# Key bias on VectorE, key work spread over the gate stage, and an earlier shift and cast

### What does this kernel compute?

```python
shift, scale, gate = adaln_params(c, w_mod, b_mod)         # silu(c) @ w_mod + b_mod, split in 3
shift_c, scale_c, gate_c = adaln_params(c_ctx, w_mod, b_mod)
h_ctx = rms_norm(ctx, norm_g) * (1.0 + scale_c) + shift_c
kc, vc = (k and v columns of h_ctx @ w_in);  kc = rms_norm(kc, k_norm_g)
h = rms_norm(x, norm_g) * (1.0 + scale) + shift
q, k, v, ga, b, cg, hh, gc = split_proj(h @ w_in)
q, k = axial_rope(rms_norm(q, q_norm_g)), axial_rope(rms_norm(k, k_norm_g))
attn = silu(ga) * softmax(q @ [kc, k].T / sqrt(128)) @ [vc, v]      # 8 query heads, 2 key heads
conv = silu(gc) * (b * short_conv(cg * hh, conv_w))                 # width 3
out = rms_norm(x + gate * (concat(attn, conv) @ w_out), final_norm_g)
```

### Which lines change?

The key bias is added on VectorE (k_bias), and bias_k lies in the buffer of gacc. Only keys 0 and 1 get bias, square and sum in the query stage; those of keys 2 to 7 are in gate steps 0 to 7, and the rotations of keys 2 to 7 in gate steps 8 to 13. The copy of the first 12 columns of the shift is emitted ahead of the last own block, the cast of an own block two blocks ahead of its use. The first 12 columns of own_mod(0) and own_mod(1) are emitted ahead of the last tile of the modulation, and ctx_shift ahead of the query steps; own_mod gives ScalarE a seventh of its 16 columns. Slots 3 and 5 are swapped, so hT0 takes the place of wsm0 and the query rotation tables (cosq, sinq) that of wsm1, and their load is emitted after the last tile of the modulation.

```diff
--- before.py
+++ after.py
@@ -323,7 +323,7 @@
     wkv2 = at("wkv2", [128, 16, 512], BF16, SL[2])
     xb = [at(f"xb{i}", [128, 16, 512], BF16, SL[s]) for i, s in enumerate((4, 3, 5))]
 
-    SQ = [SL[i] for i in (4, 3, 2, 1, 5, 0, 6, 7, 8)]
+    SQ = [SL[i] for i in (4, 5, 2, 1, 3, 0, 6, 7, 8)]
     hT = [at(f"hT{i}", [128, 16, 512], BF16, SQ[4 + i]) for i in range(2)]
     wkv = at("wkv", [128, 16, 512], BF16, SL[6])
     kraw = [at(f"kraw{t}", [128, 2, 4, 128], F32, SL[7] + 4096 * t) for t in range(8)]
@@ -344,12 +344,12 @@
     wo = [at(f"wo{i}", [128, 16, 512], BF16, SQ[s]) for i, s in enumerate((2, 3, 0, 5))]
     xo = [at(f"xo{i}", [128, D], F32, o) for i, o in enumerate((SQ[6], SQ[1], SQ[8], work0 + 12288, SQ[6] + 8192))]
 
-    sqk = [wk(f"sqk{i}", [128, 2, 4, 128], F32, o) for i, o in enumerate((8192, 12288))]
+    sqk = [wk(f"sqk{i}", [128, 2, 4, 128], F32, o) for i, o in enumerate((8192, 12288, 0))]
     t2k = wk("t2k", [128, 2, 4, 128], F32, 4096)
     tabk = [wk(f"tabk{i}", [128, 2, 512], F32, 8192 + 4096 * i) for i in range(2)]
     rotk = [wk(f"rotk{i}", [128, 2, 4, 128], BF16, 16384 + 2048 * i) for i in range(2)]
-    shiftb = [wk(f"shiftb{i}", [128, 16, 128], BF16, o) for i, o in enumerate((4096, 12288))]
-    bias_k = wk("bias_k", [128, 256], F32, 18432)
+    shiftb = [wk(f"shiftb{i}", [128, 16, 128], BF16, o) for i, o in enumerate((4096, 0))]
+    bias_k = gacc
     rstd_bc = [wk(f"rstd_bc{i}", [128, 128], F32, 8192 + 512 * i) for i in range(2)]
     rotq = [wk(f"rotq{i}", [128, 4, 128], BF16, 1024 * i) for i in range(4)]
     junkq = wk("junkq", [128, 128], BF16, 19456)[:]
@@ -464,11 +464,14 @@
         P.act(ssk_all[:, a:b], ssk_all[:, a:b], AF.Exp, scale=-0.5)
 
     def k_bias(t):
-        P.tt(G_, kraw[t][:], kraw[t][:],
+        P.tt(V_, kraw[t][:], kraw[t][:],
              bias_k[:].rearrange("p (h d) -> p h d", h=2).unsqueeze(2).broadcast_to([128, 2, 4, 128]), ALU.add)
 
-    def k_square(t, sq):
-        P.act(sq, kraw[t][:].rearrange("p h b d -> p (h b) d"), AF.Square)
+    def k_square(t, n):
+        P.act(sqk[n][:].rearrange("p h b d -> p (h b) d"), kraw[t][:].rearrange("p h b d -> p (h b) d"), AF.Square)
+
+    def k_total(t, n):
+        P.rsum(ssk[t], sqk[n][:].rearrange("p h b d -> p (h b) d"))
 
     def tab_load(t):
         P.dma("sync", f"tabk{t % 2}", tabk[t % 2][:], dr["tab"][t].rearrange("p (a n) -> p a n", a=2))
@@ -512,17 +515,23 @@
         P.settle("tabq")
 
 
-    def own_prep(j):
-        xs = x32[j // 2][:, :, (j % 2) * 128:(j % 2) * 128 + 128]
-        P.copy(ub[j % 2][:], xs)
-        P.act(sqx[j % 2][:], xs, AF.Square)
+    def own_half(j):
+        return x32[j // 2][:, :, (j % 2) * 128:(j % 2) * 128 + 128]
+
+    def own_cast(j):
+        P.copy(ub[j % 2][:], own_half(j))
+
+    def own_square(j):
+        P.act(sqx[j % 2][:], own_half(j), AF.Square)
 
     def own_block(j):
         t, blk = 6 + j // 4, j % 4
-        xs, sq, rbc = x32[j // 2][:, :, (j % 2) * 128:(j % 2) * 128 + 128], sqx[j % 2], rstd_bc[j % 2][:]
+        xs, sq, rbc = own_half(j), sqx[j % 2], rstd_bc[j % 2][:]
         kv = kv_mm(ub[j % 2][:], wkv2)
         if j < 7:
-            own_prep(j + 1)
+            own_square(j + 1)
+        if j < 6:
+            own_cast(j + 2)
         total = bank(3 + t % 2)[:, blk:blk + 1]
         x_sum(total, sq)
         for kc in range(KC):
@@ -532,10 +541,10 @@
         P.act(rbc, rbc, AF.Exp, scale=-0.5)
         P.tt(V_, xs, xs, rbc.unsqueeze(1).broadcast_to([128, 16, 128]), ALU.mult)
 
-    def own_mod(i):
+    def own_mod(i, a, b):
         x, h = x32[i][:], hT[i // 2][:, :, (i % 2) * 256:(i % 2) * 256 + 256]
-        for kc in range(KC):
-            if kc in (0, 2, 4, 6, 8, 10):
+        for kc in range(a, b):
+            if kc in (0, 2, 4, 6, 8, 10, 12):
                 P.act(h[:, kc, :], x[:, kc, :], AF.Identity, scale=gm[:, kc, 0:1], bias=m_sb[:, kc, 0:1])
             else:
                 P.ts(V_, h[:, kc, :], x[:, kc, :], gm[:, kc, 0:1], ALU.mult, m_sb[:, kc, 0:1], ALU.add)
@@ -561,8 +570,9 @@
 
     def ctx_shift():
         bk, bv = bank(6, 256), bank(6)[:, 256:512].rearrange("p (h d) -> p h d", h=2)
+        P.tt(V_, kcx[:], kcx[:], bk.rearrange("p (h d) -> p h d", h=2).unsqueeze(2).broadcast_to([128, 2, 2, 128]),
+             ALU.add)
         for blk in range(2):
-            P.tt(V_, kcx[:, :, blk, :], kcx[:, :, blk, :], bk.rearrange("p (h d) -> p h d", h=2), ALU.add)
             P.tt(V_, vcx[blk][:], vcx[blk][:], bv, ALU.add)
             P.tt(V_, V[:, blk, :, 0:128], vcx[blk][:], bias_v[:], ALU.subtract)
         P.act(t2k[:, :, 0:2, :], kcx[:], AF.Square)
@@ -591,9 +601,11 @@
     x_quarter(3)
     kv_other(4)
     load("wsm0", wsm[0], dr["w_mod"][0])
+    own_cast(0)
+    own_cast(1)
     kv_other(5)
     load("wsm1", wsm[1], dr["w_mod"][1])
-    own_prep(0)
+    own_square(0)
     own_block(0)
     mod_tile(wsm[0], 0, 5)
     load("wsm0", wsm[0], dr["w_mod"][2])
@@ -604,24 +616,23 @@
     for j in range(4, 7):
         own_block(j)
     mod_tile(wsm[0], 8, 5)
+    shift_copy(0, 12)
     own_block(7)
     load("wq0", wq[0], dr["w_in"][0])
+    own_mod(0, 0, 12)
+    shift_mm(0, 12)
+    own_mod(1, 0, 12)
+    mod_tile(wsm[1], 12, 5)
     tab_q()
-    shift_copy(0, 12)
-    shift_mm(0, 12)
-    mod_tile(wsm[1], 12, 5)
     shift_copy(12, 16)
+    own_mod(0, 12, 16)
     shift_mm(12, 16)
-    own_mod(0)
+    own_mod(1, 12, 16)
     P.copy(bias_k[:], bank(7, 256))
     P.copy(bias_v[:], bank(7)[:, 256:512].rearrange("p (h d) -> p h d", h=2))
-    for t in range(4):
-        k_bias(t)
-    own_mod(1)
-    own_mod(2)
+    own_mod(2, 0, 16)
     load("wq1", wq[1], dr["w_in"][1])
-    for t in range(4, 8):
-        k_bias(t)
+    ctx_shift()
 
     P.tt(V_, cosq[:], cosq[:], qg_sb.unsqueeze(1).broadcast_to([128, 8, 128]), ALU.mult)
     sv = sinq[:].rearrange("p c (a r j) -> p c a r j", r=2, j=32)
@@ -673,30 +684,28 @@
         pend.append(put)
 
 
-    square_at = {2: 0, 3: 1, 5: 2, 6: 3, 8: 4, 9: 5, 11: 6, 12: 7}
     for i in range(16):
         q_step(i)
         if i == 0:
-            own_mod(3)
+            own_mod(3, 0, 16)
             load("wga0", wga[0], dr["w_in"][3])
-        if i == 1:
-            ctx_shift()
-        if i == 2:
+        if i == 3:
             ctx_norm()
-        if i == 4:
+        if i == 5:
             halo()
-        if i == 6:
+        if i == 7:
             k_put(rotk[0], 2, 0, 6)
-        if i in square_at:
-            k_square(square_at[i], sqk[square_at[i] % 2][:].rearrange("p h b d -> p (h b) d"))
-        if i - 1 in square_at:
-            t = square_at[i - 1]
-            P.rsum(ssk[t], sqk[t % 2][:].rearrange("p h b d -> p (h b) d"))
+        if i in (7, 10):
+            k_bias(i // 8)
+        if i in (8, 11):
+            k_square(i // 9, i // 9)
+        if i in (9, 12):
+            k_total(i // 10, i // 10)
         if i == 13:
             tab_load(0)
             tab_load(1)
         if i == 14:
-            k_rstd(0, 64)
+            k_rstd(0, 16)
         if i == 7:
             load("wga1", wga[1], dr["w_in"][4])
 
@@ -723,15 +732,36 @@
             flush(1 - i)
         if i == 0:
             k_norm(0)
-        if i % 2 == 0:
-            t = i // 2
-            if t > 0:
+            k_rotate(0)
+            tab_load(2)
+        if i == 1:
+            k_norm(1)
+        if i == 2:
+            k_put(rotk[0], 4, CTX, 7)
+            k_rotate(1)
+            tab_load(3)
+        if i == 4:
+            k_put(rotk[1], 4, CTX + 512, 7)
+        if 2 <= i < 8:
+            k_total(i, 2)
+        if i < 6:
+            k_bias(2 + i)
+        if 1 <= i < 7:
+            k_square(1 + i, 2)
+        if i == 7:
+            k_rstd(16, 64)
+            k_norm(2)
+            k_norm(3)
+        if i >= 8 and i < 14:
+            t = i - 6
+            if t > 2:
                 k_put(rotk[(t - 1) % 2], 4, CTX + (t - 1) * 512, 7)
             k_rotate(t)
             if t + 2 < 8:
                 tab_load(t + 2)
-            if t < 7:
-                k_norm(t + 1)
+                k_norm(t + 2)
+        if i == 14:
+            k_put(rotk[0], 4, CTX + 6 * 512, 7)
         if i == 7:
             load("wcv1", wcv[1], dr["w_conv"][1].rearrange("p (k g n) -> p k g n", g=4, n=128))
     load("wgt", wgt, dr["w_gate"][0])
```

### What did one profiled run look like?

One profiled execution on the slowest core, in us unless ns is written; L12 is line 12 of the kernel. 1 busy time (PEld: TensorE's weight loads), 2 busy tenths in 40 slices (PEclk: granted clock), 3 DMA queues, 4 the chain that ended last, 5 costly groups with the idle time before them and its releaser, 6 DMA issues.

```text
span 1031.0 us, 18315 instructions; the slowest of 8 cores (1014.2 to 1031.0 us)
## 1 busy us (share of the span) xinstructions
PE 896.0 (87%) x7012; PEld 494.8 (48%) x7012; DVE 450.0 (44%) x732; ACT 528.5 (51%) x825; POOL 73.8 (7%) x70
## 2 busy tenths in 40 slices
PE   0007999997549989999999999999999999999996
PEld 0003444554224444444444444566666666666652
DVE  0002111365969876465666567555111112232235
ACT  0012676562438755100000001789999878888853
POOL 1000000000700000011111101200000000000002
PEclk9999999998868999999999999999999999999998
DMA  8999889997364447886666664662221702020125
GB/s 139 166 170 167 146 147 304 193 160 133 58 113 82 90 115 163 134 135 99 103 106 106 105 115 82 118 139 73 63 63 31 203 13 83 1 83 22 63 82 164
DMA packets 16645, 116.78 MB, mean 113 GB/s; under 512 B 1840, under 2 KB 1840, under 8 KB 9648
## 3 DMA queue, kind: packets, MB, share of 16 engines
q0 software_dynamic: 6624, 83.89, 46.7%
q1 hardware_dynamic: 9936, 31.73, 10.3%
HBM read 177.48 MB, written 12.58 MB: 184 GB/s over the span
## 4 chain that ended last, share of the span: by engine, by line
PE 75%; DMA 8%; DVE 7%; ACT 6%; issue 4%; ACTq 0%; DVEq 0%; POOL 0%; POOLq 0%
PE PS L173 74%; DMA wst<-w_mod 7%; ACT PT L192 3%; DVE hT L200 1%; ACT sqx L192 1%; DVE qn L195 1%; PE PS L176 1%; DVE t2q L195 1%; ACT junkq L192 0%; DVE ssk L215 0%; ACT rsx L192 0%; DVE ub L212 0%; DVE kraw L200 0%; DVE xo L195 0%; DMA cst<-cst 0%
## 5 line engine op out<-in xcount | busy, mean ns | idle before, releaser
L192 ACT ACTIVATE PT<-PS,smx 128x1024 bf16<-128x1024 f32 x272 | 294.9, 1113 | 53.4 <-PE PS L173 50.7
L173 PE MATMUL PS<-hT,wcv 128*128 128x512 bf16 x1024 | 230.6, 380 | 0.0
L173 PEld LDWEIGHTS PS<-V,PT 128*128 128x128 bf16 x2176 | 147.6, 99 | 65.1 <-issue 13.6
L173 PE MATMUL PS<-V,PT 128*128 128x130 bf16 x2176 | 169.9, 222 | 0.7 <-ACT PT L192 0.4
L173 PE MATMUL PS<-qT,KT 128*128 128x512 bf16 x544 | 165.8, 387 | 2.6 <-ACT PT L192 1.8
L173 PEld LDWEIGHTS PS<-hT,wcv 128*128 128x128 bf16 x1024 | 98.8, 98 | 118.7 <-issue 4.9
L173 PE MATMUL PS<-wkv,xb 128*128 128x512 bf16 x384 | 89.5, 387 | 0.0
L173 PE MATMUL PS<-wo,mixC 128*128 128x512 bf16 x256 | 78.3, 388 | 1.3 <-DVE mixA L195 1.3
L208 DVE SCALAR_TENSOR_TENSOR gacc<-wgt,s_f,gacc 128x256 f32<-128x256 bf16 x120 | 73.7, 614 | 12.6
L173 PEld LDWEIGHTS PS<-qT,KT 128*128 128x128 bf16 x544 | 50.2, 99 | 54.8 <-issue 15.7
L173 PE MATMUL PS<-s_bf,wst 128*128 128x2 bf16 x256 | 7.4, 165 | 78.1 <-DMA wst<-w_mod 78.1
(11 more groups left out here) (138 smaller groups left out, 915.3 us busy)
## 6 DMA issues: line engine op xcount, KB each, us to landing
wcv<-w_conv POOLq DMA_DIRECT2D x8, 2048.0 KB, 16.9
xb<-xT POOLq DMA_DIRECT2D x6, 2048.0 KB, 38.0
wst<-w_mod POOLq DMA_DIRECT2D x4, 2048.0 KB, 37.9
x<-xq POOLq DMA_DIRECT2D x4, 2048.0 KB, 26.4
wsm<-w_mod POOLq DMA_DIRECT2D x4, 2048.0 KB, 18.9
wgt<-w_gate POOLq DMA_DIRECT2D x8, 1024.0 KB, 16.0
wo<-w_out POOLq DMA_DIRECT2D x4, 2048.0 KB, 17.5
out<-xo SPq DMA_DIRECT2D x14, 512.0 KB, 3.4
```

Of the source, the lines that this page charges most:

```text
L173: self.op("tensor", lambda e: e.matmul(out, lhsT, rhs, start=start, stop=stop), [out], [lhsT, rhs], signal)
L192: self.op("scalar", lambda e: e.activation(out=out, in_=in_, func=func, **kw), outs, ins)
```

### How long did it take before?

| What | Value |
|---|---|
| Time, median of 3 runs (lowest, highest) | 1031.23 us (1031.16, 1031.57) |
| Profiled execution: time; span of the slowest core | 1032.58 us; 1031.0 us |
| TensorE matmul, busy over the span | 896.0 us, 87% |
| VectorE, ScalarE, GpSimd busy | 450.0, 528.5, 73.8 us |
| TensorE busy from 240 to 310 us; from 310 to 340 us | 38.3 of 70 us; 30 of 30 us |
| Granted clock, 280 to 290 us and 300 to 310 us | 0.55, 0.50 |
| First query weights (wq): issue; median landing of a wq load | 239.07 us; 16.9 us later |
| First query matmul; first gate matmul; first convolution matmul | 257.23; 348.67; 415.25 us |
| Landing of a load of the key rotation table: median; longest | 4.6; 17.1 us |
| Last gate-stage rotation ends; gate sum starts, after its weights landed | 413.55; 424.50 us |

### What happened to the run time?

Run time went down by 2.5%.

The changed kernel takes 1005.02 us (1004.03 to 1006.63, 4 runs) against 1031.4 us for the kernel before (4 runs): the ratio is 0.9746, 95% interval 0.9722 to 0.9769. It is 26.4 us faster, inside the forecast range of 999 to 1017 us and 2 us under the forecast. Executions of the same kernel fall into a fast and a slower state, in which the cores of one die show a lower granted clock: the times in this document are medians of the fast ones, and the profiled execution before lies just inside the slower one (cores 4 to 7 at a clock of 0.966 and 1029.6 us, cores 0 to 3 at 0.977 and 1019.2 us, medians).

The account below looks back on a forecast made before the run. TensorE was taken to wait for vector work between the stages: 30.3 us of waits and about 6 us of slow clock, 36 in all. 36 - 3 - 3 - 9 + 3 = 24 us gained: predicted 1007 us, range 999 to 1017.

Parts of the forecast that it names:

- GpSimd beside VectorE: Before the query steps: GpSimd's key bias slows VectorE, a t2q pair taking 4.25 us beside it against 0.76 us alone.
- Both query stalls go: TensorE's waits of 13.1 us for rotated queries and 11.1 us for the third query step mostly vanish.
- The start of the query stage: Query weights land late, so it starts only about 3 us earlier; roughly 3 us of shift gain becomes that wait.
- The lower clock: About 6 us of matmuls that ran at the lower granted clock after idle stretches are regained.
- ScalarE's context rstd: In the query stage, at step 3, it still waits for VectorE, costing 2 to 3 us.
- The gate stage gives time back: Gate stage: 9 us lost to rotations, a first wait and table loads, 3 us regained from an old wait.
- bunched rotations: Six rotations in gate steps 8 to 13, 5.0 us each against 3.9 us a step: about 1.1 us wait a step.
- an old wait that goes: The 3.0 us wait before the first gate transposes disappears.
- The first wait for a late key: Gate stage: TensorE waits some 3 us for the first of the six rotations.
- late table loads: Gate stage: a table load beside a weight load, 17.1 us at the longest, may add 2 us.
- The convolution: Convolution stage only shifts; in the losing case late gate sum weights help stall it, ending at about 1036 us.

Follow-up runs that it names:

- The key part alone: Kernel before, with key bias on VectorE, two keys in the query stage, six in the gate stage, rotations bunched: 1016.23 us, ratio 0.9888.
- the front part alone: Changed kernel with key work and context shift as before; early shift copy, casts, swapped slots and early modulation remain: 1015.54 us, ratio 0.9877.

### Why was the prediction right, and which of its steps were not?

**The main cause.** The kernel was 26.4 us faster because TensorE's two stalls early in the query stage, 12.2 and 11.1 us, are gone: on every core that stage fell from some 91 us to some 62 us. The first stall was VectorE's: it was held up for 15.5 us beside GpSimd's key biases, and it had all of the modulation to do after the last modulation tile. The second was, by the traces, ScalarE's, whose context norm and first key square, each waiting for VectorE, stood ahead of the sums that the next query step needs. Moving only the key work (bias to VectorE, six of eight keys' bias, squares and sums to the gate stage, context norm one step later) took 11.5 us off. Doing only the rest ahead of the query stage (shift copy, casts, early modulation in swapped slots) took 12.6 us off. Both without the early context shift took 2.09% off, some 21.5 us. The early context shift adds 3 to 4 us by the traces. The last 3.6 us of the difference between the two profiled executions are a higher granted clock behind the gate stage, which the change did not make.

**GpSimd beside VectorE: right.** The prediction read from a pass pair of 4.25 us, against 0.76 us alone, that the biases held VectorE up. With the eight biases on VectorE at their old place and nothing else changed, the kernel became 7.7 us faster although VectorE had 9.3 us more to do. With the context shift placed beside the biases, one pass of 0.43 us took 9.89 us and ended 0.3 us after the last of four adds. It was held until they were over.

The Trainium skill, page "SBUF — State Buffer", section "SBUF: two separate sides", says that GpSimd and a VectorE instruction with two SBUF inputs contend for a shared port pair, which is an exclusive lock, held for a whole instruction while the other blocks. The traces agree with the blocking, and a pass that read PSUM in place of a second SBUF input took 0.68 us beside the adds, as alone. The wait of 9.89 us spanned four adds and not one.

**Both query stalls go: right, but half of the reason is not.** The prediction said that most of 30.3 us of waits would vanish. The two query stalls, 12.2 and 11.1 us, did, and the wait for the shift copy fell from 6.1 to 0.9 us. The prediction put the second stall down to ScalarE's stand of 23.59 us behind the context square. That stall does not follow the stand: with the bias on VectorE at its old place ScalarE stood 17.18 us and the second stall was 10.9 us, and with only the work ahead of the query stage changed it stood 14.87 us and the stall was 9.6 us. Moving the context shift alone changed nothing in the total (ratio 0.9996): the second stall fell by 5.2 us and the first grew by 4.5 us. The key work alone, with the context norm a step later, cut the second stall to 4.3 and 1.3 us. Put back late in the changed kernel the context shift costs 3.8 us in the query stage. So two things ended the second stall, the early shift and, as far as the traces tell, the new order of ScalarE's context and key work; the prediction named the first.

**The start of the query stage: right.** The forecast was a start 3 us earlier and 3 us turned into a wait for the first query weights. On the slowest core the start came 2.3 us earlier, with a wait of 3.0 us for these weights. Over the eight cores it moved from 254.6 to 259.3 us to 245.2 to 254.9 us, so this agreement rests on one core of each execution.

**The lower clock: mis-sized.** The prediction counted on 6 us of matmuls that would run at the full clock again. The 256 query matmuls were busy 63.4 us before and 61.1 us after, 2.3 us less. The steps behind the old stalls run at full clock again, but the first 64 matmuls took 17.65 us, against 14.9 us for the 64 before (9.12 and 5.77). The granted clock was 0.50 from 250 us on, already before the wait for the weights began at 251.95 us, until shortly before 260 us, and 0.81 from 266 to 272 us.

The Trainium skill, page "TensorE: Matmul & The Clock Gate", section "Part 1: The HAM clock gate (the "warmup" mystery)", has 1.2 GHz as the idle level of the array. The granted clock of 0.50 is that level; the 0.81 came while TensorE was busy, and its cause stays open.

**ScalarE's context rstd: wrong.** The prediction charged 2 to 3 us for it in the query stage. ScalarE did wait 3.63 us for the sum, but TensorE waited for nothing there after the change.

**The gate stage gives time back: right in kind, short in size.** The net forecast was 6 us (9 for bunched rotations, table loads and a first wait, less 3 for an old wait that goes). The stage grew by 8.9 us, and TensorE's waits in it from 4.8 to 12.3 us. The first wait for a late key was put at 3 us and was 5.64 us, as the third key's rotation stood behind ScalarE: a table load of 1.28 us, the rstd, and the scaling of that key, some 2.4 us. The granted clock from 360 to 380 us was 0.83, but the gate matmuls were busy 59.1 us against 58.9 us before, so the clock explains next to nothing of the growth. The old waits at the stage's start did not go: 1.8 and 3.0 us before, 2.0 and 2.2 us after. Of the five rotations that were to cost 1.1 us each, two did, with waits of 1.2 us. The 2 us for late table loads did not come: they landed after 5.1 us at the longest. With all five later rotations and the loads counted, the terms that the prediction names here add up to 10.5 us, and not to the 9 that it put down.

**The convolution: right.** The last rotation ended at 390.2 us (388.98 + 1.23), and the gate sum began at 400.53 us, 7.6 us into the convolution stage against 9.3 us before. TensorE waited nowhere for it.

The total is near in part by luck, because misses cancel. By stretches the prediction's terms come to 3.1 us gained at the start (6.1 less 3), 27.2 us in the query stage (24.2 of stalls and 6 of clock, less 3) and 6 us lost in the gate stage. Measured were 2.3, 28.9 and 8.9 us, and 3.6 us of clock behind them that the prediction did not have.

### What carries over to other kernels?

Work put on GpSimd is not off VectorE's path when VectorE's passes beside it read two SBUF tensors or are SBUF-to-SBUF scalings as here: compare the same pass with and without GpSimd busy before moving anything, since here eight adds cost VectorE less time on its own queue (9.3 us) than beside it (15.5 us: 8.1 on the modulation, 7.4 on four passes of the first query step). Giving VectorE fewer passes beside the adds does not cut that price: with nine in place of twenty it was again 8.1 us. An instruction that stands long behind a wait is not for that reason a cause; it can be a mark of what is late ahead of it, and moving it pays only once that is gone. When work is spread into a stage with slack, the chain of its dependent steps (sum, table load, rstd, scaling, rotation) can set the longest wait: VectorE idled 4.68 us in it here.

### What did the runs show that had not been expected?

- A single VectorE pass of 128x256 elements waited through four GpSimd adds in a row (9.89 us, ending with the fourth), while in the kernel before each of several VectorE passes got in after about one add (2.64 us for passes of 0.69 us). What decides between the two was not tried.
- The two parts of the change nearly add up, though both work on the same first stall: ratios of 0.9888 and 0.9877 alone, 0.9791 together. With the early context shift as well it is 0.9746. The key part alone takes its second stall down too, and the front part alone does not.
- The price of the lower clock at the start of the query stage does not go by the wait for the weights alone. The first 64 matmuls took 17.65 us in the changed kernel, 15.66 us in the same kernel with the late context shift (a wait of 2.83 us) and 15.28 us with only the front part (2.71 us), against 14.22 us with the bias on VectorE in place, where nothing was waited for.
